# Shared sums between the searches for the first tokens, and counters read behind the first body, in a mixture-of-experts block on one core

### What is the reference?

```python
def moe_ffn(x, w_router, router_bias, w_e_gate, w_e_up, w_e_down, w_s_gate, w_s_up, w_s_down):
    ...
    scores = jax.nn.sigmoid((t @ w_router).astype(jnp.float32))
    ...
    _, e_idx = lax.top_k(jnp.where(e_mask, sel_scores, -jnp.inf), TOP_K)      # 8 of 64 experts for each token
    ...
    def expert(acc, xs):
        wg, wu, wd, g = xs
        h = jax.nn.silu(t @ wg) * (t @ wu)
        return acc + g[:, None] * (h @ wd), None

    routed, _ = lax.scan(expert, jnp.zeros_like(t), (w_e_gate, w_e_up, w_e_down, gates.T))
    shared = (jax.nn.silu(t @ w_s_gate) * (t @ w_s_up)) @ w_s_down
    return (routed + shared).reshape(B, S, D)
...
h = layer_norm(ALPHA * h + mix, ln1_g[l], ln1_b[l])
ffn = moe_ffn(h, ...)
h = layer_norm(ALPHA * h + ffn, ln2_g[l], ln2_b[l])
```

### Which lines change?

The four shared sums, which VectorE did in one piece after the three searches and the counters, are split: one behind each of the first three searches (the first of them behind the wait for the stored rows of h), the fourth behind the counters. The positions of chunks 1 and 2 are computed before the third search. TensorE's first transposition (rows_t) waits for three sums and the rest of the body for the fourth. Every engine but SP reads the counter n_int into a register behind the first body and no longer ahead of it.

```diff
--- before.py
+++ after.py
@@ -672,10 +672,10 @@
             pool.wait_ge(S["st_h"], 16 * NT)
             for i in range(XBUF):
                 first_gather(i)
+            body(0, first=True)
             pool.wait_ge(S["nch_ready"], 1)
             n_mid = pool.value_load(n_int[0:1, 0:1], min_val=BODIES - 2, max_val=BODIES * MAXC - 2)
             n_end = pool.snap(n_mid + 1)
-            body(0, first=True)
             with pool.Fori(1, n_end) as n:
                 body(pool.snap(n * ROUNDS))
             i0 = pool.snap(n_end * ROUNDS)
@@ -865,9 +865,6 @@
             for t in range(AHEAD):
                 shared_t(t)
 
-            act.wait_ge(S["nch_ready"], 1)
-            n_mid = act.value_load(n_int[0:1, 0:1], min_val=BODIES - 2, max_val=BODIES * MAXC - 2)
-            n_end = act.snap(n_mid + 1)
 
             def rows_t(i, r, early=False):
 
@@ -910,6 +907,9 @@
 
             rows_t(0, 0, True)
             body(0, 0, first=True)
+            act.wait_ge(S["nch_ready"], 1)
+            n_mid = act.value_load(n_int[0:1, 0:1], min_val=BODIES - 2, max_val=BODIES * MAXC - 2)
+            n_end = act.snap(n_mid + 1)
             with act.Fori(1, n_end) as n:
                 body(act.snap(n * ROUNDS), n)
             i0 = act.snap(n_end * ROUNDS)
@@ -1179,12 +1179,10 @@
                 dve.wait_ge(S["sh_si"], t + 1)
                 v.tensor_tensor(h_e[:, t], silu_g[:, t], bank(f"sg{t}")[:, DE:2 * DE], ALU.mult).then_inc(S["sh_h"], 1)
 
-            def shared_y(t):
-                for half in range(2):
-                    dve.wait_ge(S["units"], made(f"sd{t}{half}"))
-                    av = acc[:, t, half * 512:(half + 1) * 512]
-                    v.scalar_tensor_tensor(av, av, ALPHA, bank(f"sd{t}{half}"), ALU.mult, ALU.add)\
-                        .then_inc(S["sh_y"], 1)
+            def shared_y(t, half):
+                dve.wait_ge(S["units"], made(f"sd{t}{half}"))
+                av = acc[:, t, half * 512:(half + 1) * 512]
+                v.scalar_tensor_tensor(av, av, ALPHA, bank(f"sd{t}{half}"), ALU.mult, ALU.add).then_inc(S["sh_y"], 1)
 
 
             def per_tile(r, n=NE):
@@ -1383,6 +1381,8 @@
                 v.tensor_scalar(idx_p[:, i:i + 1], slot_v[:, i, 0:1], BIG, None, ALU.add).then_inc(S["pre_v"], 1)
 
             first_indices(0)
+            dve.wait_ge(S["st_h"], 16 * NT)
+            shared_y(0, 0)
             v.tensor_tensor(place_2[:, :, 0:CAP], slot_own[:].unsqueeze(1).broadcast_to([P, NT, CAP]),
                             item(2).unsqueeze(2).broadcast_to([P, NT, CAP]), ALU.is_equal)
             v.tensor_tensor(place_2[:, :, CAP:P],
@@ -1390,7 +1390,11 @@
                             item(3).unsqueeze(2).broadcast_to([P, NT, QUAD]), ALU.is_equal).then_inc(S["place2_v"], 1)
 
             first_indices(1)
+            shared_y(0, 1)
+            positions(1)
+            positions(2)
             first_indices(2)
+            shared_y(1, 0)
             link(v.tensor_reduce(n_max[:, 0:1], ps[:, 7, NT * NE:(NT + 1) * NE], AX.X, ALU.max))
             link(v.tensor_scalar(n_max[:, 1:2], n_max[:, 0:1], float(CAP), None, ALU.is_gt))
             for c in range(2, MAXC):
@@ -1399,10 +1403,8 @@
             v.tensor_scalar(n_int[:], n_max[:, MAXC - 1:MAXC], float(BODIES), float(BODIES - 2), ALU.mult, ALU.add)\
                 .then_inc(S["nch_ready"], 1)
 
-            dve.wait_ge(S["st_h"], 16 * NT)
-            shared_y(0)
-            shared_y(1)
-            for c in range(1, MAXC):
+            shared_y(1, 1)
+            for c in range(3, MAXC):
                 ins = positions(c)
             link(ins)
             link(v.tensor_copy(column(6), R[5]))
@@ -1411,11 +1413,11 @@
             link(v.tensor_tensor(R[5], R[5], column(6), ALU.subtract))
             link(v.tensor_copy(column(7), R[5]))
             v.tensor_tensor(column(8), R[5], column(7), ALU.subtract).then_inc(S["meta_v"], 1)
+
+            body(0, 0, 0, BODY, first=True)
             dve.wait_ge(S["nch_ready"], 1)
             n_mid = dve.value_load(n_int[0:1, 0:1], min_val=BODIES - 2, max_val=BODIES * MAXC - 2)
             n_end = dve.snap(n_mid + 1)
-
-            body(0, 0, 0, BODY, first=True)
             with dve.Fori(1, n_end) as n:
                 body(dve.snap(n * ROUNDS), n, dve.snap(n * BODY), dve.snap(n * BODY + BODY))
             i0 = dve.snap(n_end * ROUNDS)
@@ -1879,12 +1881,13 @@
             shared_down(1, 0)
             first_slots(2)
             shared_down(1, 1)
+            pe.wait_ge(S["sh_y"], 2 * AHEAD - 1)
+            rows_t(0, 0, 0, True)
+            pe.wait_ge(S["sh_y"], 2 * AHEAD)
+            body(0, 0, 0, BODY, first=True)
             pe.wait_ge(S["nch_ready"], 1)
             n_mid = pe.value_load(n_int[0:1, 0:1], min_val=BODIES - 2, max_val=BODIES * MAXC - 2)
             n_end = pe.snap(n_mid + 1)
-            pe.wait_ge(S["sh_y"], 2 * AHEAD)
-            rows_t(0, 0, 0, True)
-            body(0, 0, 0, BODY, first=True)
             with pe.Fori(1, n_end) as n:
                 body(pe.snap(n * ROUNDS), n, pe.snap((n % BODIES) * BODY), pe.snap(((n + 1) % BODIES) * BODY))
             i0 = pe.snap(n_end * ROUNDS)
```

### Where does the old version spend its time?

The page is one execution under the profiler, slowest core; times in us unless marked ns, Lnnn a source line. Parts: engine busy times, 40 slices in busy tenths (PEclk is TensorE's granted clock), DMA queues, the critical chain, the costliest instruction groups (busy, mean ns, idle before and its releaser), DMA issues.

```text
span 1009.2 us, 17383 instructions
## 1 busy us (share of the span) xinstructions
PE 951.2 (94%) x6758; PEld 422.8 (42%) x6758; DVE 371.2 (37%) x951; ACT 235.1 (23%) x470; POOL 134.4 (13%) x153
## 2 busy tenths in 40 slices
PE   7999999988999989999999998998998999998985
PEld 4444488753456533333333332333332433332332
DVE  1057895485363752222221111211211221110468
ACT  1224712353231111111211111211211221111112
POOL 3000321010000101111121110210210121110000
PEclk9999999989999989999999998999998999999998
DMA  8014123026003878999999999999999999999982
GB/s 296 1 42 168 54 72 125 1 84 260 1 1 139 327 287 322 405 384 412 400 392 411 386 395 371 383 392 386 388 398 371 382 395 416 397 394 417 368 358 121
DMA packets 60809, 285.15 MB, mean 283 GB/s; under 512 B 9920, under 2 KB 20416, under 8 KB 33888
## 3 DMA queue, kind: packets, MB, share of 16 engines
q1 hardware_dynamic: 46656, 250.90, 62.5%
q0 software_dynamic: 14112, 33.68, 8.7%
HBM read 271.96 MB, written 29.36 MB: 299 GB/s over the span
## 4 chain that ended last, share of the span: by engine, by line
PE 65%; DMA 21%; DVE 9%; issue 2%; ACT 1%; SPq 1%; DVEq 0%; POOLq 0%; ACTq 0%
PE ps L1824 25%; DMA arena<-in_w_e_up 15%; PE ps L1847 12%; PE ps L1675 6%; PE ps L1508 5%; PE ps L1593 4%; PE ps L1809 3%; DMA arena<-in_w_e_down 2%; DMA arena<-y_rows 2%; DVE arena L1028 2%; DVE top L1026 2%; DMA arena<-in_w_in 1%; PE ps L1645 1%; PE ps L1655 1%; PE ps L1921 1%
## 5 line engine op out<-in xcount | busy, mean ns | idle before, releaser
L1824 PE MATMUL ps<-arena 128*32 128x512 f32 x3072 | 350.6, 609 | 17.8 <-DMA arena<-in_w_e_up 16.7
L690 ACT ACTIVATE arena<-ps 128x512 f32<-128x512 f32 (+5 forms) x260 | 139.4, 575 | 291.7 <-PE ps L1847 148.5
L1824 PEld LDWEIGHTS ps<-arena 128*32 128x32 f32 x3072 | 96.1, 112 | 229.9 <-issue 210.0
L1847 PE MATMUL ps<-arena 128*32 128x512 f32 x1536 | 173.6, 592 | 0.9 <-DMA arena<-in_w_e_down 0.9
L1317 DVE SCALAR_TENSOR_TENSOR arena<-ps,slot_v,arena 128x256 f32<-128x256 f32 x48 | 23.2, 484 | 302.5 <-ACT arena L889 302.5
L661 POOL DMA_INDIRECT y_rows<-arena,idx_s x48 | 48.6, 1013 | 472.3 <-DVE arena L1324 472.3
L1847 PEld LDWEIGHTS ps<-arena 128*32 128x32 f32 x1536 | 49.6, 110 | 114.9 <-issue 114.9
L889 ACT ACTIVATE arena<-ps 128x256 f32<-128x256 f32 x48 | 18.4, 384 | 324.0 <-PE ps L1824 324.0
L1508 PE MATMUL ps<-arena 128*128 128x512 f32 x176 | 78.5, 603 | 2.9 <-DMA arena<-in_w_in 2.9
L1324 DVE COPY arena<-ps 128x512 f32<-128x512 f32 x48 | 33.2, 692 | 120.6 <-PE ps L1847 120.6
L1809 PEld LDWEIGHTS ps<-ident,arena 128*128 128x128 f32 x384 | 46.5, 194 | 42.4 <-issue 38.9
(11 more groups left out here) (268 smaller groups left out, 721.3 us busy)
## 6 DMA issues: line engine op xcount, KB each, us to landing
arena<-in_w_e_gate SPq DMA_DIRECT2D x64, 1024.0 KB, 10.0
arena<-in_w_e_up SPq DMA_DIRECT2D x64, 1024.0 KB, 22.2
arena<-in_w_e_down SPq DMA_DIRECT2D x64, 1024.0 KB, 21.8
arena<-y_rows SPq DMA_DIRECT2D x12, 1024.0 KB, 20.0
arena<-in_w_in SPq DMA_DIRECT2D x8, 1024.0 KB, 5.2
arena<-in_w_out SPq DMA_DIRECT2D x2, 2048.0 KB, 9.4
arena<-y_rows SPq DMA_DIRECT2D x8, 512.0 KB, 16.3
arena<-in_x SPq DMA_DIRECT2D x4, 512.0 KB, 5.2
```

Of the source, the lines that this page charges most:

```text
L690: return a.activation(o, i, ACT.Copy)
L1824: last = m(ps[c * QUAD:(c + 1) * QUAD, 2 + i2(r), :], xgT[:, i2(r), k * P + c * QUAD:k * P + (c + 1) * QUAD], w[:, :, k], start=k == 0, st ...
L1847: last = m(ps[c * QUAD:(c + 1) * QUAD, 5 + half, :], heT_x[:, i2(r), k * P + c * QUAD:k * P + (c + 1) * QUAD], w[:, k, half * 512:(half + ...
```

### What were the times without the change?

| what | before |
|---|---|
| time, median of 3 runs | 1014.12 us (1013.74 to 1015.01) |
| the profiled execution | 1010.93 us, span 1009.2 us |
| PE busy | 951.2 us, 94% of the span |
| granted clock of PE, 353.0 to 356.9 us | 1.00 of full speed |
| granted clock of PE, 358.2 to 359.2 and 359.2 to 365.0 us | 0.50 and 0.51 |
| granted clock of PE, 365 to 369 and 369 to 373 us | 1.00 and 1.00 |
| mean busy share of the DMA engines, 370 to 390, 390 to 410, 410 to 450, 450 to 520 us | 0.84, 0.94, 0.97, 0.99 |
| chain that ended last | PE 65%, DMA 21%, DVE 9% |

### Did it help?

Run time stayed within half a per cent, down by 0.44%.

In the first comparison six executions of the changed kernel took 1005.89 to 1011.19 us (a seventh, at 2199.43 us, is left out of the ratio), and seven of the kernel before took 1013.74 to 1015.91 us, median 1014.98. The median of all seven of the changed kernel is 1010.82 us, that of the six 1010.5. The ratio is 0.9956, interval 0.9936 to 0.9975: about 4.5 us less.

What follows compares the result with a forecast made beforehand. TensorE was taken to set the pace up to the first body, with weight loads following it later. Gains of 1.9 + 2.9 = 4.8 us, less 0.6, gave about 4.2 us less: 1009.9 us, range 1008.0 to 1013.2.

Steps and rivals of the forecast that it cites:

- The first transposition: At TensorE's wait before the first body: the first gather ends it, not the four sums; start about 1.9 us earlier.
- The reads: Between first body and loop: register reads, hidden before, cost time; 0.6 us taken off for them and idle DMA engines.
- The clock: In the first gate and up product: with 0.7 and 1.1 us idle the clock holds, which gives 2.9 us.
- What reaches the end: At the later weight loads: they wait for TensorE to free slots, so nearly all of 4.8 us should carry.
- the metadata: Ahead of slots_of(0): the metadata come 1.7 us earlier, by about 361.5, before they are needed.
- The milder of the two bad outcomes: At the first gate and up product: the clock stays low without a stall at the loop's entry; kernel at 1012.5 us.

### Why was the prediction right, and where a step was off?

The kernel was forecast at 1009.9 us (1008.0 to 1013.2); it measured 1010.82 us as the median, 0.9956 of before in one comparison and 0.9978 in a second. The forecast gain was 4.2 us. The first comparison gave 4.5 us (2.5 to 6.5), the second 2.2 us (0.9 to 3.5), and 4.2 lies outside that interval. So the mechanism was forecast rightly, and that the number came so near in the first comparison is in part luck. The main cause of the gain is that TensorE ends its first gate and up product 4.7 to 4.8 us sooner. All moments here are counted from its first product behind the router, the first position count, and the stretch is the way from there to the end of that gate and up product: 21.78 us instead of 26.56, and 21.88 in a second trace. About 2.0 us of it is an earlier first transposition and 2.8 us is a clock that doesn't fall.

- **The first transposition.** Forecast: with three sums done early, the first gather ends the wait, 1.9 us sooner. It did: the transposition came at 12.42 us instead of 14.41, its 0.64 us of idle ended with the gather, which landed 4.30 us after its issue. The Trainium skill, "DMA: Bandwidth & Descriptors", section "Anatomy of one DMA — SWDGE (gpsimd) path", puts a fixed 2.0 us on each such DMA; by its formula 512 KB would take an estimated 3.2 us. The trace has 4.3, and the measurement decides.
- **The reads.** The forecast saw in the move of the reads of the counter only a cost, and took off 0.6 us for that and for idle DMA engines. That was wrong in its sign. Moved alone, with the sums in one piece, they changed nothing (a stretch of 26.62 us, ratio 0.999 with an interval of 0.9975 to 1.0006). But with the sums split and the reads left ahead of the body, TensorE started 1.02 us behind the write of the counter, the stretch was 24.44 us, and 2.7 of the 4.8 us were missing, 1.5 of them by the clock. That is read from the traces; the times of that kernel and of the changed one (1010.76 and 1010.05 us, 12 executions of each) are too near each other to show it. The wait for the sums had hidden a read that became the next limit. At the loop's entry the reads cost nothing that shows: from the end of the first product to the first load that TensorE waits for it was 147.39 us before and 147.36 after. So nothing of the 0.6 us shows there.
- **The clock.** Forecast: with 0.7 and 1.1 us of idle it holds, worth 2.9 us. It held in both traces of the changed kernel (granted 1.00 where it had been 0.51, the product 7.07 us and not 9.88). That idle time is what makes it fall was shown by filling the idle time of the kernel before with products that nobody reads: again 7.07 us, in the two kernels filled so, with the transposition 1.5 and 11.0 us later. In all, the clock fell in the four traces with the longer idle times and held in the four with the shorter ones. But the term is not one size, and the forecast took it from a single execution. A second trace of the kernel before, with idle times equal to the hundredth, had the half clock for about 3 us instead of 7 and the product at 8.77 us: there the fall costs 1.7 us. With the reads alone moved, and the same idle times, the product took 9.93 us. The Trainium skill says in "TensorE: Matmul & The Clock Gate", Part 1, that the monitor behind the clock runs free of the kernel, so that the place of a change differs between executions of one kernel. The three traces with the same idle times agree: 9.88, 8.77 and 9.93 us.
- **What reaches the end.** Forecast: nearly all, since the weight loads follow TensorE. In all eight traces the way from the end of the first product to the first load that TensorE waits for was 147.35 to 147.42 us, whether the product ended 26.6, 21.8 or 34.6 us behind the first count. So the metadata (ready 18.95 us behind the first count, 20.66 before: 1.7 us sooner, as forecast) and the weight loads that wait for them gave nothing of their own up to there. A delay of 8.0 us put on TensorE at this place came out as 8.3 us (5.3 to 11.3) at the end, which agrees with all of it arriving but does not rule out that up to a third is given back.
- **The milder of the two bad outcomes.** The forecast put a kernel whose clock stays low, with no stall at the loop, at 1012.5 us. Its own terms, 1.9 us gained and nothing to 0.6 us taken off, give 1012.2 to 1012.8, so its sum does not give 1012.5 as it stands. The clock stayed low in neither trace of the changed kernel.
- **Why single pairs hide it.** The two profiled spans differ by 0.7 us only. The changed one reached the first position count 2.53 us later, in work that the change doesn't touch, and it lost 1.6 us behind the first load (494.3 against 492.7 us). Both are of the size of what the unchanged kernel does from one execution to the next: its two traces differ by 2.26 us in the first count (342.52 and 344.78) and by 2.2 us in the rest of the span (492.7 and 494.9), and over all eight traces these were 342.18 to 346.43 and 492.6 to 494.9 us. The clock has a part in it: from 200 to 300 us the granted clock was 0.95 in the first trace of before, 0.93 in the first of the changed kernel and 0.91 in the second of each. How much of the differences it makes was not worked out. The stretch is the place where the change can be read.

The two comparisons gave 4.5 us (2.5 to 6.5) and 2.2 us (0.9 to 3.5). Their intervals meet, but the second lies below what the stretch gives even with the smaller fall of the clock (25.46 less 21.88 us, 3.6). The granted clocks point to one reason: over the whole span their mean was 0.9747 in the 12 executions of the changed kernel and 0.9732 in the 35 of before, worth an estimated 1.5 us of full clock (0.1 to 2.9) and not 2.8. With the 2.0 us of the earlier transposition that makes about 3.5. Whether the fall is absent in some executions of before, or a part of the gain is given back behind the first load, was not measured, so the rest stays open.

### What carries over to other kernels?

When work is moved out from under a wait, look at what that wait was hiding: here a register read that cost nothing before was worth 2.7 us of the stretch afterwards, and only both edits together brought the whole 4.8 us of it. Idle time on TensorE can cost twice, in the waiting and in the clock behind it: here an end to the wait that came 2.0 us sooner also saved 1.7 to 2.9 us of a product at half clock. So count both, but take the clock's share from more than one execution. For a change of a few microseconds, compare a stretch with fixed ends around the change, not spans.

### What did the runs show of the hardware that was not expected?

TensorE started 1.02 us behind the write of a counter that it first reads into a register, and the profile named another wait for that time; behind VectorE's sums alone it started 0.06 us after they ended. The same two idle times (2.63 and 1.11 us) were followed by a half clock of about 7 us in two executions and about 3 us in another; 1.78 and 1.16 us of idle were followed by one in part of the product too (8.59 us), while 0.64 and 1.16 us, and 0.74 and 1.16, were not (7.07 us both times). Between the two idle times stand eight transpositions (about 1.1 us); no run separates their part in this from that of the idle time.
